# A step with a mixture of 16,384 single-neuron experts on one core: expert products in fp32 instead of three split bf16 products, with the work between its stages dealt out anew

## The chip, the cores and the metric

The kernel runs on one core of one Trainium2 chip. TensorE (PE; its weight loads are told apart as PEld), VectorE (DVE), ScalarE (ACT) and GpSimd (POOL) each work through their own list of instructions in order, SyncE (SP) starts most DMAs, and semaphores join the lists. The metric is the device time of one execution in microseconds; less is better.

## What is computed

Two layers work on 640 tokens (128 of a context, 512 latent) of 1024 numbers: a gated recurrence in layer 0, attention in layer 1, and behind each a retrieval over 128 x 128 experts, on which the change lies. A token scores 128 + 128 keys in each of 8 heads, 16 experts a head are picked, and

```python
def _peer(x, w_q, sub_keys, u, v):
    q = (x @ w_q).reshape(T, PEER_HEADS, 2, PEER_DQ_HALF)
    s = jnp.einsum('thpd,hpnd->thpn', q, sub_keys, preferred_element_type=jnp.float32)
    s1, i1 = lax.top_k(s[:, :, 0], PEER_TOPK)
    s2, i2 = lax.top_k(s[:, :, 1], PEER_TOPK)
...
    best, pos = lax.top_k(cand, PEER_TOPK)
    eidx = jnp.take_along_axis(cidx, pos, axis=-1)
    gate = jax.nn.softmax(best, axis=-1)
...
        hb = jax.nn.gelu(jnp.einsum('tkd,td->tk', u[ib], xb), approximate=False)
        return jnp.einsum('tk,tkd->td', gb * hb, v[ib])
```

All inputs are fp32. After each sub-layer the result is added to the tokens with a gain that comes from a modulation of the conditioning vector.

## The kernel before

Five blocks of 128 tokens are treated in two ways. For the first three blocks (384 tokens, `TD`) every expert is computed for every token: 128 expert blocks (tiles) of 128 experts. A tile's hidden product is u (1024 x 128, 512 KB) times the 384 tokens in 8 steps of 128; its GELU is multiplied by a dense map of gates, and the output product adds gate x hidden times v (128 x 1024, 512 KB) to six banks that stay in PSUM over all 128 tiles. For the last two blocks (`NG`) the 128 picked rows of each token are fetched by indirect DMAs of 1 MB (u and v side by side), two of them a row pair: 128 pairs a layer, each two dot products (L718), a product with the gate (L725) and two updates of a sum (L732) on DVE. A ring of 8 slots holds the rows; class `Gather`, L676 to L745.

Each tile's product was made of three bf16 products. u is split into a high part (ACT, a copy) and a low part (POOL or DVE, a subtraction), v and gate x hidden likewise, and the tokens once a layer (`h_hi`, `h_lo`); PE adds high x high, high x low and low x high.

Each layer passes four stages, and a stage starts when the one before it is done on all engines:

- `peer_scores`: queries and scores in fp32 on PE, top 16 on DVE.
- `peer_select`: DVE merges the candidates of five token blocks in three parts each, with row pairs between them: (2, 2, 4) behind the parts of the last four blocks, 32 in all. Beside it, class `EarlyHidden` computes hidden products of tiles ahead of time and stores them (192 KB each): 60 tiles in layer 0, 80 in layer 1. In layer 0 alone, class `Modulation` also makes the modulation of layer 1: 48 pieces, each a 512 KB load on SP's queue (L70, two buffers) and 8 products of 128 x 2 on PE (L77). `select_times` holds a table of durations; from it ACT, POOL and PE take at which tile they turn to an exponential, a transpose or a row pair.
- `peer_gates`: DVE builds one-hot maps for 8 tokens at a time, PE multiplies them (16 products with strided operands, 48 such units), ACT stores the gates. 24 more tiles and 24 row pairs lie between.
- `peer_experts`: hidden products of the tiles left over (44 and 24), gates and stored hidden values loaded, gate x hidden on DVE, output products of all 128 tiles on PE, and the remaining 72 row pairs.

What SP does in `peer_select` matters below. Its list is, for every tile m: the loads of the modulation pieces that PE will use before tile m (`pieces(m)`), then the load of u for tile m + 2, which waits until POOL has made the low part of the tile that was in that buffer (L772). PE's list is, for every tile m: the pieces up to `pieces(m)`, a transpose if one is due, then tile m. The lines:

```python
            for m in range(tiles):
                while mod and mod.loaded < pieces(m):
                    mod.sp(sp)
                eh.sp(sp, m + 2)
```

## Time and profile before

| | us |
|---|---|
| median of 3 runs | 5297.94 |
| the runs | 5285.31 to 5306.24 |
| the profiled execution, its own time | 5298.06 |
| its span, first to last instruction | 5295.9 |
| PE busy | 4338.5 (82%) |
| DVE busy | 3836.4 (72%) |
| POOL busy | 1769.8 (33%) |
| ACT busy | 1357.8 (26%) |
| mean DMA rate over the span | 207 GB/s |

A matmul in the profile lasts from its start to its modelled end, and neighbours overlap, so its pitch is read from one start to the next and the busy time of PE overstates its work. An fp32 matmul has two records, a bf16 matmul one. PEclk is the clock granted to TensorE: 1.00 is 2.4 GHz, 0.50 is 1.2 GHz, and a mean between tells how often it was at either. A group of rows names the line, the engine, the operation, output <- inputs, and behind the bar or in brackets how long the engine had been idle and what ended that.

### The profile page before, as it was taken

The page shows a single profiled execution, that of the slowest core. Times are in us where ns is not written, and L with a number is a line of the kernel's source. Part 1 is how long each engine was busy: PE and PEld are TensorE (multiplying, and loading weights), DVE is VectorE, ACT ScalarE, POOL GpSimd, SP SyncE. Part 2 cuts the span into 40 slices and gives each one's busy share as a digit, 9 for nine tenths or more (in the row PEclk, how much of TensorE's full clock was granted, in tenths as well). Part 3 has the DMA queues.
Part 4 walks back from the last instruction along what each step waited for, and adds up shares of the span by engine and source line. Part 5 has one row for each costly group of instructions (what it writes and reads, how often), then busy time and mean ns, then how long its engine had stood idle before and what let it go on. Part 6 is the DMA issues. An engine that isn't in the chain of part 4 may idle for free. (4 is left out here: it accounts for less than half of the span.)

```text
span 5295.9 us, 58699 instructions
## 1 busy us (share of the span) xinstructions
PE 4338.5 (82%) x20602; PEld 2557.4 (48%) x20718; DVE 3836.4 (72%) x6453; ACT 1357.8 (26%) x2049; POOL 1769.8 (33%) x960
## 2 busy tenths in 40 slices
PE   8999885988888987777878877997777997777777
PEld 8776663555554543433333455554434554333333
DVE  0155555477888877767998666268998886799997
ACT  0111010112223432222222245113222442222222
POOL 0000000005554323435765000005664333467774
PEclk9999997998887778999999989999897778899998
DMA  5101100128887777778997100116777777899995
GB/s 200 60 23 43 44 25 29 49 72 332 311 310 270 285 260 264 285 267 307 343 333 261 55 8 4 56 45 240 286 275 259 284 276 273 297 347 337 339 339 207
DMA packets 341223, 1098.56 MB, mean 207 GB/s; under 512 B 29424, under 2 KB 181104, under 8 KB 271984
## 3 DMA queue, kind: packets, MB, share of 16 engines
q0 software_dynamic: 73728, 536.90, 26.8%
q1 hardware_dynamic: 236720, 471.16, 26.0%
q10 hardware_dynamic: 30528, 87.31, 4.2%
q8 instruction: 142, 2.33, 0.2%
q14 instruction: 105, 0.86, 0.0%
HBM read 1004.03 MB, written 91.23 MB: 207 GB/s over the span
## 5 line engine op out<-in xcount | busy, mean ns | idle before, releaser
L785 POOL TENSOR_TENSOR eh_ulo_sl_p<-eh_ust_sl_p,eh_uhi_sl_p 128x1024 bf16<-128x1024 f32 x140 | 340.8, 2439 | 2054.1 <-ACT eh_uhi_sl_p L781 2052.8
L718 DVE CUSTOM_DVE_ANT_0 room_p<-room_p,hx_p 128x1024 f32<-128x1024 f32 x512 | 834.6, 1662 | 171.7 <-DMA room_p<-in_uv,ga_eidx_p 154.2
L1211 POOL TENSOR_TENSOR ex_vlo_p<-ex_vst_p,ex_vhi_p 128x1024 bf16<-128x1024 f32 x256 | 688.4, 2689 | 751.0 <-ACT ex_vhi_p L1236 745.3
L732 DVE SCALAR_TENSOR_TENSOR ga_acc_p<-room_p,ga_gw_p,ga_acc_p 128x1024 f32<-128x1024 f32 x504 | 762.3, 1553 | 21.4 <-issue 1.3
L706 POOL DMA_INDIRECT room_p<-in_uv,ga_eidx_p x512 | 632.7, 1236 | 418.6 <-DVEq L733 316.3
L1180 PE MATMUL ex_psF_p<-ex_vhi_p,ex_ghi_p 128*128 128x512 bf16 x1497 | 477.0, 400 | 250.5 <-DVE ex_glo_p L1257 247.9
L814 PE MATMUL eh_psH_sl_p<-h_hi_p,eh_uhi_sl_p 128*128 128x384 bf16 x1120 | 398.2, 356 | 158.8 <-POOL eh_ulo_sl_p L785 158.4
L1180 PE MATMUL ex_psF_p<-ex_vhi_p,ex_glo_p 128*128 128x512 bf16 x1498 | 473.5, 397 | 2.7 <-issue 0.9
L1180 PE MATMUL ex_psF_p<-ex_vlo_p,ex_ghi_p 128*128 128x512 bf16 x1497 | 473.4, 397 | 2.4 <-issue 0.4
L814 PE MATMUL eh_psH_sl_p<-h_lo_p,eh_uhi_sl_p 128*128 128x384 bf16 x1120 | 396.0, 354 | 0.0
L814 PE MATMUL eh_psH_sl_p<-h_hi_p,eh_ulo_sl_p 128*128 128x384 bf16 x1120 | 394.3, 352 | 0.0
L1180 PEld LDWEIGHTS ex_psF_p<-ex_vhi_p,ex_ghi_p 128*128 128x128 bf16 x1536 | 149.1, 102 | 461.2 <-DVE ex_glo_p L1257 289.9
L725 DVE TENSOR_TENSOR ga_gw_p<-ga_ge_p,ga_gsel_p 128x2 f32<-128x2 f32 x256 | 264.0, 1031 | 129.6 <-ACT ga_ge_p L744 106.8
L312 PE MATMUL rec_psA<-rec_hT,rec_wst 128*128 128x128 f32 (+1 forms) x1024 | 311.1, 451 | 47.7 <-DMA rec_wst<-in_rec_w_in 38.8
L814 PE MATMUL ex_psH_p<-h_hi_p,ex_uhi_p 128*128 128x384 bf16 x544 | 202.1, 371 | 172.5 <-DVE ex_ulo_p L1253 170.3
L1060 PE MATMUL gt_ps_p<-gt_ohh_p,gt_oh_p 128*128 128x128 bf16 x768 | 316.8, 413 | 27.5 <-DVEq L1048 27.5
L1236 ACT ACTIVATE ex_vhi_p<-ex_vst_p 128x1024 bf16<-128x1024 f32 x256 | 268.0, 1047 | 246.3 <-PE ex_psF_p L1180 233.1
L1061 PE MATMUL gt_ps_p<-gt_ohl_p,gt_oh_p 128*128 128x128 bf16 x768 | 317.6, 414 | 0.0
L594 PE MATMUL ps_psA_p<-room_p,ps_wst_p 128*128 128x128 f32 (+1 forms) x1024 | 286.2, 439 | 16.3 <-ACTq L137 16.3
L1257 DVE TENSOR_TENSOR ex_glo_p<-ex_gh_p,ex_ghi_p 128x384 bf16<-128x384 f32 x256 | 209.9, 820 | 80.0 <-ACT ex_ghi_p L1242 68.4
L1242 ACT ACTIVATE ex_ghi_p<-ex_gh_p 128x384 bf16<-128x384 f32 x256 | 132.7, 518 | 490.5 <-DVE ex_gh_p L1274 478.2
L1180 PEld LDWEIGHTS ex_psF_p<-ex_vlo_p,ex_ghi_p 128*128 128x128 bf16 x1536 | 156.6, 102 | 201.4 <-issue 35.5
(241 smaller groups left out, 7499.2 us busy)
## 6 DMA issues: line engine op xcount, KB each, us to landing
ex_vst_p<-in_uv SPq DMA_DIRECT2D x256, 512.0 KB, 6.6
eh_ust_sl_p<-in_uT SPq DMA_DIRECT2D x140, 512.0 KB, 4.7
gates<-gt_gs_p ACTq DMA_DIRECT2D x24, 2048.0 KB, 12.0
...
ex_ust_p<-in_uT SPq DMA_DIRECT2D x68, 512.0 KB, 5.3
...
ada_wst<-in_ada_w SPq DMA_DIRECT2D x48, 512.0 KB, 3.5
```

The source lines that it names most:

```text
L312: last = nc.tensor.matmul(out, lhs, rhs, start=(k == 0), stop=(k == KD - 1))
L594: last = nc.tensor.matmul(psA[s % 2][:, col], wst[s][:, k, :], hT[:, k, tok], start=(k == 0), stop=(k == KD - 1))
L706: self.nc.gpsimd.indirect_dma_start(self.slot[s % self.RING], None, self.uv, bass.IndirectOffsetOnAxis(self.eidx[:, s:s + 1], 0)).then_inc ...
L718: nc.vector.tensor_tensor_reduce(out=row, in0=row, in1=self.hx[:, s // W, :], scale=1.0, scalar=0.0, op0=ALU.mult, op1=ALU.add, accum_out= ...
L732: nc.vector.scalar_tensor_tensor(acc[:], row, self.gw[:, s:s + 1], acc[:], op0=ALU.mult, op1=ALU.add)
L785: self.nc.gpsimd.tensor_tensor(self.u_lo[m % 2][:], self.ust[m % 2][:], self.u_hi[m % 2][:], ALU.subtract).then_inc(self.ul, 1)
L814: last = nc.tensor.matmul(ps, a[:, k, :], b[:, k, :], start=(m == 0), stop=(m == len(prods) - 1))
L1060: nc.tensor.matmul(o, oh2[n % 3][:, :, x], ohh[n % 3][:, :, x], start=True, stop=False)
L1061: last = nc.tensor.matmul(o, oh2[n % 3][:, :, x], ohl[n % 3][:, :, x], start=False, stop=True)
L1180: last = nc.tensor.matmul(psF[:, t, x, :], a[n % 4][:, P * t:P * t + P], b[n % 3][:, BANK * x:BANK * x + BANK], start=(n == 0 and i == 0), ...
L1211: nc.gpsimd.tensor_tensor(v_lo[n % 3][:], vst[n % 3][:], v_hi[n % 3][:], ALU.subtract).then_inc(v_low, 1)
L1236: nc.scalar.activation(v_hi[n % 3][:], vst[n % 3][:], ACT.Copy).then_inc(v_high, 1)
```

## The change

The three-way split is gone. `hidden_products` and `output` multiply the fp32 u, v, gate x hidden and tokens (`hd`) directly: 8 products instead of 24 for a hidden tile, 6 instead of 18 for an output tile. With it go the copies of u, v and gate x hidden on ACT, the subtractions on POOL (u early, v) and DVE (u late, gate x hidden, tokens), and their buffers. Buffers of u are three instead of two, everywhere. In `EarlyHidden` the load of u for a tile waits for the hidden product that read the buffer (`hp`) where it waited for POOL's low part (`ul`), and PE waits for the load itself. POOL's lists hold the gathers alone, bounded by the ring. Gates are loaded for 8 tiles at a time instead of 4, and loads are issued two to four tiles ahead in `peer_experts`.

The work is also dealt out anew. Early tiles in `peer_select`: 46 and 64 (were 60 and 80). Row pairs there: (3, 3, 4) and (2, 2, 3) behind the parts, 40 and 28 in all (were 32 and 32). Row pairs in `peer_gates`: 20 (were 24). To `peer_experts` fall 58 and 40 hidden tiles (were 44 and 24) and 68 and 80 pairs (were 72 and 72). The table of durations is new.

```diff
     def sp(self, sp, m):
         if m >= self.tiles:
             return
-        if m >= 2:
-            sp.wait_ge(self.ul, m - 1)
-        sp.dma_start(self.ust[m % 2][:], self.uT[self.base + m]).then_inc(self.u_in[m % 2], 16)
-
...
+        if m >= self.DEPTH:
+            sp.wait_ge(self.hp, m - self.DEPTH + 1)
+        sp.dma_start(self.ust[m % self.DEPTH][:], self.uT[self.base + m]).then_inc(self.u_in[m % self.DEPTH], 16)
 
     def pe(self, pe, m):
-        pe.wait_ge(self.ul, m + 1)
+        pe.wait_ge(self.u_in[m % self.DEPTH], 16 * (m // self.DEPTH) + 16)
...
-        hidden_products(self.nc, self.psH[m % 2][:, 0:TD], self.u_hi[m % 2], self.u_lo[m % 2],
-                        self.h_hi, self.h_lo).then_inc(self.hp, 1)
+        hidden_products(self.nc, self.psH[m % 2][:, 0:TD], self.ust[m % self.DEPTH], self.hd).then_inc(self.hp, 1)
...
-def hidden_products(nc, ps, hi, lo, h_hi, h_lo):
-
-    prods = [(a, b, k) for k in range(KD) for a, b in ((hi, h_hi), (hi, h_lo), (lo, h_hi))]
-    for m, (a, b, k) in enumerate(prods):
-        last = nc.tensor.matmul(ps, a[:, k, :], b[:, k, :], start=(m == 0), stop=(m == len(prods) - 1))
+def hidden_products(nc, ps, u, hd):
+
+    for k in range(KD):
+        last = nc.tensor.matmul(ps, u[:, k, :], hd[:, k, :], start=(k == 0), stop=(k == KD - 1))
     return last
...
         @block.sync
         def _(sp):
-            for s in range(2):
+            for s in range(eh.DEPTH):
                 eh.sp(sp, s)
             if mod:
                 mod.start(sp)
             for m in range(tiles):
                 while mod and mod.loaded < pieces(m):
                     mod.sp(sp)
-                eh.sp(sp, m + 2)
+                eh.sp(sp, m + eh.DEPTH)
 
         @block.gpsimd
         def _(pool):
-            for m in range(tiles):
-                eh.take_low(pool, m)
-                if m * span >= row_at[0] * tiles:
-                    gather.issue(pool, passed(pair_at, m) + gather.RING // 2 - 1)
             gather.issue(pool, len(pair_at) + gather.RING // 2 - 1)
 
...
+            def up(n):
+                if n >= late:
+                    return
+                if n >= 3:
+                    sp.wait_ge(made, n - 2)
+                sp.dma_start(ust[n % 3][:], uT[n]).then_inc(u_in[n % 3], 16)
+
...
+            for n in range(2):
+                up(n)
+            gate(0)
+            for n in range(2):
+                stored(n)
...
+                gate(n + 4)
+                stored(n + 2)
                 if n >= 3:
-                    sp.wait_ge(v_low, n - 2)
+                    sp.wait_ge(added, n - 2)
                 sp.dma_start(vst[n % 3][:], uv[P * n:P * n + P, D:2 * D]).then_inc(v_in[n % 3], 16)
 
         @block.tensor
...
 
             def output(n):
-                pe.wait_ge(g_low, n + 1)
-                pe.wait_ge(v_low, n + 1)
-                prods = ((g_hi, v_hi), (g_hi, v_lo), (g_lo, v_hi))
+                pe.wait_ge(v_in[n % 3], 16 * (n // 3) + 16)
+                pe.wait_ge(gated, n + 1)
                 for t in range(ND):
-                    for i, (a, b) in enumerate(prods):
-                        for x in range(2):
-                            last = nc.tensor.matmul(psF[:, t, x, :], a[n % 4][:, P * t:P * t + P],
-                                                    b[n % 3][:, BANK * x:BANK * x + BANK],
-                                                    start=(n == 0 and i == 0), stop=(n == NK - 1 and i == 2))
+                    for x in range(2):
+                        last = nc.tensor.matmul(psF[:, t, x, :], gh[n % 3][:, P * t:P * t + P],
+                                                vst[n % 3][:, BANK * x:BANK * x + BANK],
+                                                start=(n == 0), stop=(n == NK - 1))
...
-                if n + 1 < late:
-                    hidden(n + 1)
-                if n >= 2:
-                    output(n - 2)
...
 
         @block.gpsimd
         def _(pool):
-            for n in range(NK):
-                pool.wait_ge(v_high, n + 1)
-                nc.gpsimd.tensor_tensor(v_lo[n % 3][:], vst[n % 3][:], v_hi[n % 3][:], ALU.subtract).then_inc(v_low, 1)
-                gather.issue(pool, begun + paired(max(n - 1, 0)) + ahead - 1)
+            gather.issue(pool, gather.PAIRS)
 
...
+                if n >= 3:
+                    dve.wait_ge(added, n - 2)
                 nc.vector.tensor_tensor(gh[n % 3][:].rearrange("p (b t) -> p b t", t=TB),
...
-    tiles = 60 if ada else 80
+    tiles, pairs = (46, (3, 3, 4)) if ada else (64, (2, 2, 3))
     late = NK - tiles - GATE_TILES
```

Where the order of instructions moves, three places matter. The semaphores' names below are those of earlier stages whose numbers are used again; `rec_st_ld` is `ul` before and `hp` after, and the one on the loads of pieces is `cols`.

SP's list at the start of layer 0's `peer_select`, before (L773 loads u, L70 a modulation piece):

```order
L773 DMA eh_ust0_sl_p0<-in_uT 128x1024
L773 DMA eh_ust1_sl_p0<-in_uT 128x1024
L64 DMA ada_bias_p0<-in_ada_b 128x96
L70 DMA ada_wst0_p0<-in_ada_w 128x1024
L773 DMA eh_ust0_sl_p0<-in_uT 128x1024 [waits rec_st_ld]
L70 DMA ada_wst1_p0<-in_ada_w 128x1024
L773 DMA eh_ust1_sl_p0<-in_uT 128x1024 [waits rec_st_ld]
L70 DMA ada_wst0_p0<-in_ada_w 128x1024 [waits ps_seen_p0]
L773 DMA eh_ust0_sl_p0<-in_uT 128x1024 [waits rec_st_ld]
```

and after:

```order
L767 DMA eh_ust0_sl_p0<-in_uT 128x1024
L767 DMA eh_ust1_sl_p0<-in_uT 128x1024
L767 DMA eh_ust2_sl_p0<-in_uT 128x1024
L64 DMA ada_bias_p0<-in_ada_b 128x96
L70 DMA ada_wst0_p0<-in_ada_w 128x1024
L70 DMA ada_wst1_p0<-in_ada_w 128x1024
L767 DMA eh_ust0_sl_p0<-in_uT 128x1024 [waits rec_st_ld]
L70 DMA ada_wst0_p0<-in_ada_w 128x1024 [waits ps_sfree_p0]
L767 DMA eh_ust1_sl_p0<-in_uT 128x1024 [waits rec_st_ld]
```

The load of u that a piece stands behind waited for POOL's low part of the tile before last, and now waits for a finished hidden product; the first piece that PE needs for tile 1 is the one behind the load with `ust0`, its second.

PE's list there, from the end of tile 0 to the start of tile 1, before:

```order
L814 MATMUL eh_psH0_sl_p0<-h_lo_p0,eh_uhi0_sl_p0 128x384
L814 MATMUL eh_psH0_sl_p0<-h_hi_p0,eh_ulo0_sl_p0 128x384
L77 MATMUL ada_ps_p0<-cond,ada_wst1_p0 128x2 [waits rec_fin]
L77 MATMUL ada_ps_p0<-cond,ada_wst1_p0 128x2 x7
L814 MATMUL eh_psH1_sl_p0<-h_hi_p0,eh_uhi1_sl_p0 128x384 [waits rec_st_ld]
L814 MATMUL eh_psH1_sl_p0<-h_lo_p0,eh_uhi1_sl_p0 128x384
```

and after, from the start of tile 0:

```order
L793 MATMUL eh_psH0_sl_p0<-hd_p0,eh_ust0_sl_p0 128x384 [waits rec_psb_read]
L793 MATMUL eh_psH0_sl_p0<-hd_p0,eh_ust0_sl_p0 128x384 x7
L77 MATMUL ada_ps_p0<-cond,ada_wst0_p0 128x2 [waits rec_otr]
L77 MATMUL ada_ps_p0<-cond,ada_wst0_p0 128x2 x7
L793 MATMUL eh_psH1_sl_p0<-hd_p0,eh_ust1_sl_p0 128x384 [waits rec_accr]
L793 MATMUL eh_psH1_sl_p0<-hd_p0,eh_ust1_sl_p0 128x384 x7
```

A tile is 8 products and no longer 24 (each fp32 product stands for two records of the profile), and the piece (`ada_wst`) still comes first in each tile.

PE's list in `peer_experts` of layer 1, the end of one output tile and the next hidden tile, before:

```order
L1180 MATMUL ex_psF_p1<-ex_vlo0_p1,ex_ghi0_p1 128x512 x2
L1180 MATMUL ex_psF_p1<-ex_vhi0_p1,ex_glo0_p1 128x512 x2
L1180 MATMUL ex_psF_p1<-ex_vhi0_p1,ex_ghi0_p1 128x512 x2
L1180 MATMUL ex_psF_p1<-ex_vlo0_p1,ex_ghi0_p1 128x512 x2
L1180 MATMUL ex_psF_p1<-ex_vhi0_p1,ex_glo0_p1 128x512 x2
L814 MATMUL ex_psH_p1<-h_hi_p1,ex_uhi1_p1 128x384 [waits rec_fin,rec_st_sv]
L814 MATMUL ex_psH_p1<-h_lo_p1,ex_uhi1_p1 128x384
```

and after, with the hidden product ahead of it:

```order
L793 MATMUL ex_psH_p1<-hd_p1,ex_ust2_p1 128x384 [waits rec_osr,rec_z]
L793 MATMUL ex_psH_p1<-hd_p1,ex_ust2_p1 128x384 x7
L1154 MATMUL ex_psF_p1<-ex_vst0_p1,ex_gh0_p1 128x512 [waits rec_otr,rec_zfree]
L1154 MATMUL ex_psF_p1<-ex_vst0_p1,ex_gh0_p1 128x512 x5
L793 MATMUL ex_psH_p1<-hd_p1,ex_ust0_p1 128x384 [waits rec_osr,ada_b_in_0]
```

The output product follows the hidden product two tiles ahead of it, where it was computed two tiles later than its gate, and waits for the load of v and the gate's product alone.

## Rows read from the trace of the kernel before

**Rows 1.** Busy us of each engine by stage (x instructions), PEclk, DMA share, GB/s.

```profile
1159.00:1625.00 466.00, 379.40 (x2217) 254.15 (x2217) 390.96 (x617) 113.60 (x171) 240.11 (x130) 0.84 0.81 303
1625.00:1958.00 333.00, 326.17 (x1344) 185.20 (x1344) 291.83 (x361) 135.97 (x120) 111.95 (x72) 0.74 0.76 278
1958.00:2931.00 973.00, 748.27 (x3338) 347.68 (x3400) 771.46 (x849) 262.35 (x420) 490.91 (x266) 0.91 0.79 286
3577.60:4062.00 484.40, 356.45 (x1929) 194.87 (x1929) 426.79 (x616) 143.86 (x211) 291.57 (x150) 0.90 0.76 271
4062.00:4400.00 338.00, 328.32 (x1344) 185.90 (x1344) 291.95 (x361) 135.92 (x120) 109.58 (x72) 0.74 0.75 274
4400.00:5296.00 896.00, 667.96 (x2866) 298.64 (x2920) 754.44 (x829) 239.20 (x379) 525.50 (x266) 0.91 0.84 305
...
4650.00:5200.00 550.00, 408.61 (x1663) 171.48 (x1696) 505.00 (x523) 149.71 (x236) 387.85 (x190) 0.93 0.93 339
```

**Rows 2.** Who waited for whom on PE: `peer_select`, layer 0, then layer 1.

```profile
PE ada_ps_p L77 <- DMA ada_wst_p<-in_ada_w: 62.8, 19, 18.2
...
PE eh_psH_sl_p L814 <- POOL eh_ulo_sl_p L785: 132.3, 56, 18.5
```

**Rows 3.** Timeline of DVE: start us, us, line, operation, shapes.

```profile
2603.13 1.22 DVE L718 CUSTOM_DVE_ANT_0 room_p<-room_p,hx_p 128x1024 f32<-128x1024 f32 x1
...
2604.27 3.15 DVE L718 CUSTOM_DVE_ANT_0 room_p<-room_p,hx_p 128x1024 f32<-128x1024 f32 x1
...
2619.15 0.16 DVE L725 TENSOR_TENSOR ga_gw_p<-ga_ge_p,ga_gsel_p 128x2 f32<-128x2 f32 x1
...
3577.81 2.29 DVE L933 TENSOR_TENSOR sl_cand_p<-vals_p 128x2048 f32<-128x2048 f32 x1 [1.04 <-PEq L550]
...
3615.22 2.29 DVE L933 TENSOR_TENSOR sl_cand_p<-vals_p 128x2048 f32<-128x2048 f32 x1
...
4196.76 2.48 DVE L732 SCALAR_TENSOR_TENSOR ga_acc_p<-room_p,ga_gw_p,ga_acc_p 128x1024 f32<-128x1024 f32 x2
```

**Rows 4.** fp32 products in `peer_scores`: timeline of PE, weight loads of the line.

```profile
1025.58 8.82 PE L594 MATMUL ps_psA_p<-room_p,ps_wst_p 128*128 128x128 f32 x32
1034.24 1.28 PE L603 MATMUL ps_psB_p<-ps_wst_p,ps_qT_p 128*128 128x128 f32 x10
...
L594 PEld LDWEIGHTS ps_psA_p<-room_p,ps_wst_p 128*128 128x128 f32 x1024 | 154.5, 194 | 127.9 <-issue 125.3 <-ACTq L137 2.5
```

**Rows 5.** One tile (L814) and the gate products behind it in `peer_gates`, PE.

```profile
4199.66 0.50 PE L814 MATMUL eh_psH_gt_p<-h_hi_p,eh_uhi_gt_p 128*128 128x384 bf16 x1
...
4204.39 0.33 PE L814 MATMUL eh_psH_gt_p<-h_hi_p,eh_uhi_gt_p 128*128 128x384 bf16 x1
4204.55 0.33 PE L814 MATMUL eh_psH_gt_p<-h_lo_p,eh_uhi_gt_p 128*128 128x384 bf16 x1
...
4205.85 0.39 PE L1060 MATMUL gt_ps_p<-gt_ohh_p,gt_oh_p 128*128 128x128 bf16 x1
...
4213.31 0.50 PE L814 MATMUL eh_psH_gt_p<-h_hi_p,eh_uhi_gt_p 128*128 128x384 bf16 x1
```

**Rows 6.** Layer 0's `peer_select` and its end: SP's issues (SPq) and PE.

```profile
1293.45 0.33 SPq L773 DMA_DIRECT2D eh_ust_sl_p<-in_uT  x1
1293.82 0.65 SPq L70 DMA_DIRECT2D ada_wst_p<-in_ada_w  x1
...
1301.28 3.57 PE L77 MATMUL ada_ps_p<-cond,ada_wst_p 128*128 128x2 f32 x16 [3.73 <-DMA ada_wst_p<-in_ada_w]
...
1363.21 1.84 PE L77 MATMUL ada_ps_p<-cond,ada_wst_p 128*128 128x2 f32 x16
...
1628.82 0.43 PE L1060 MATMUL gt_ps_p<-gt_ohh_p,gt_oh_p 128*128 128x128 bf16 x1 [12.62 <-DVEq L1048]
```

**Rows 7.** Issue to landing: pieces in layer 0's `peer_select`, v in 4650 to 5200.

```profile
DMA to landing us min/median/max: 4.4/5.6/14.2
...
ex_vst_p<-in_uv SPq DMA_DIRECT2D x93, 512.0 KB, 7.0
```

**Rows 8.** DMA from 1220 to 1260, the densest 40 us.

```profile
DMA packets 3344, 16.73 MB, mean 418 GB/s; under 512 B 355, under 2 KB 971, under 8 KB 1867
```

More of the change, by code:

```diff
@@ L807, in finish, with select_times, peer_select @@
             act.wait_ge(self.sv[s], 16 * ((self.tiles - s + 1) // 2))
[L810 to L814 removed]
+def hidden_products(nc, ps, u, hd):
+    for k in range(KD):
+        last = nc.tensor.matmul(ps, u[:, k, :], hd[:, k, :], start=(k == 0), stop=(k == KD - 1))
     return last
 SELECT_ORDER = list(range(ND, NT)) + list(range(ND))
[L819 to L826 removed]
+SELECT_PARTS = ((2.4, 2.8, 6.6), (2.8, 3.8), (1.8, 4.5, 4.5, 6.0))
+PAIR_TIME = 5.4
+def select_times(pairs):
+    t, ex, row, done = 0.0, [], [], []
     for o in range(NT):
         for j in range(3):
[L829 removed]
+            t += sum(SELECT_PARTS[j])
             if j == 1:
[L831 removed]
+                ex.append(t)
             if j == 2:
[L833 to L840 removed]
+                row.append(t)
+            for _ in range(pairs[j] if o > 0 else 0):
+                t += PAIR_TIME
+                done.append(t)
+    return t, ex, row, done
+def peer_select(nc, cst, vals, idxs, pk, gather, early, tiles, pairs, tag, ada=None):
     with nc.cleanup_on_exit(), ExitStack() as ctx:
@@ L998, in _ @@
                         third(o, t)
-                    for _ in range(SELECT_PAIRS[j] if o > 0 else 0):
+                    for _ in range(pairs[j] if o > 0 else 0):
                         gather.pair(dve)
@@ L1048, in _ @@
                 dve.drain().then_inc(oh, 1)
-                if n % per == per - 1:
+                while gather.paired < pairs + paired(n):
                     gather.pair(dve)
@@ L1067, in _ @@
         def _(pool):
-            for m in range(GATE_TILES):
-                eh.take_low(pool, m)
-                gather.issue(pool, pairs + m + ahead)
-            gather.issue(pool, pairs + GATE_TILES + ahead)
+            gather.issue(pool, pairs + GATE_PAIRS + ahead)
         @block.scalar
         def _(act):
-            for s in range(2):
-                eh.take_high(act, s)
             for n in range(NU):
@@ L1101, in _, with peer_experts @@
                 sp.wait_ge(sv[s], 16 * (NBL // 2))
-def peer_experts(nc, cst, modT, uT, uv, gates, hid, gather, late, h_hi, h_lo, tag):
-    J, TB = 4, 32
+def peer_experts(nc, cst, modT, uT, uv, gates, hid, gather, late, hd, tag):
+    J, TB = 8, 32
     with nc.cleanup_on_exit(), ExitStack() as ctx:
@@ L1278, in _ @@
                     gather.pair(dve)
-            low(NK - 1)
             dve.drain().then_inc(last_sum, 1)
@@ L1306, in peer @@
             idxs = c1.enter_context(nc.sbuf_tensor("idxs" + tag, [P, NT, 2 * PH, TK], F32))
-            peer_scores(nc, cst, modT, wqk, h_hi, h_lo, hx, room, vals, idxs, tag)
-            peer_select(nc, cst, vals, idxs, pk, gather, (uT, h_hi, h_lo, hid, late), tiles, tag, ada)
-        peer_gates(nc, cst, pk, gates, gather, (uT, h_hi, h_lo, hid, late + tiles), tag)
-        peer_experts(nc, cst, modT, uT, uv, gates, hid, gather, late, h_hi, h_lo, tag)
+            peer_scores(nc, cst, modT, wqk, hd, hx, room, vals, idxs, tag)
+            peer_select(nc, cst, vals, idxs, pk, gather, (uT, hd, hid, late), tiles, pairs, tag, ada)
+        peer_gates(nc, cst, pk, gates, gather, (uT, hd, hid, late + tiles), tag)
+        peer_experts(nc, cst, modT, uT, uv, gates, hid, gather, late, hd, tag)
 NQ, NKV = AH * HD // P, AKV * HD // P
```

160 lines of the change are left out of this document (48 added, 112 removed).

## The prediction

> **What bounds the kernel now.** I read the busy shares first (82% PE, 72% DVE, in the table of the profile above), then the table by stage [rows 1], since each stage has its own limit. In layer 1's `peer_select` (3577.6 to 4062) PE waits 132.3 us for POOL's low parts [rows 2]. In `peer_gates` PE is busy 326 of 333 us at a mean clock of 0.74 and is the bound. In the later part of `peer_experts` (4650 to 5200) DVE is busy 505 of 550 us and the DMA share is 0.93; that is 93 tiles, 5.9 us each [rows 1, 7].
>
> Why DVE is so full is seen in single instructions. A dot product of a row takes 1.22 us, and the next of the same kind 3.15 us [rows 3], in a stretch where POOL is busy 388 of 550 us [rows 1]. So POOL's subtractions and DVE's two-input operations hold each other up. A row pair takes 5.3 us undisturbed: 2 x 1.22 for the dots, 0.16 for the gate, 2.48 for two updates, some 0.2 between them [rows 3].
>
> In layer 0's `peer_select` (466 us) there is a third customer: PE has to wait for modulation pieces, 62.8 us in all [rows 2].
>
> **PE's new price.** Rows of fp32 are in the trace: 32 records, which are 16 products over 5120 columns, take 8.66 us from the first start to the start of the next group, at clock 1.00 and with one weight load a record hidden behind them [rows 4]. That is 0.541 us for 320 columns, so a hidden tile (8 x 384 columns) costs 5.2 us and an output tile (6 x 512) also 5.2 us. In bf16 the pitch is 0.16 us for 384 columns (4204.39 to 4204.55, [rows 5]), so by columns 0.216 for 512: 24 x 0.162 = 3.9 us and 18 x 0.216 = 3.9 us. PE's work grows by a third. DVE and POOL lose the splits and the collisions. In the stages that DVE or POOL bounded this pays until PE is the bound.
>
> **`peer_select`, layer 1 (now 484 us).** DVE: the first token block, without pairs, runs from 3577.81 to 3615.22, 37 us with some collisions in it [rows 3], so five take about 180; 28 pairs at 5.3 add 150: 330 us. PE: 64 x 5.2 = 333 us. The two run side by side, nearly level. With 6 us for the first load, 13 us between the last product and the next stage [rows 6], and 5 for mutual waits: 357 us, **127 less**. Ends: 340 and 385.
>
> **`peer_select`, layer 0 (now 466 us).** By work alone DVE needs 180 + 40 x 5.3 = 392 us, PE 46 x 5.2 + 48 x 1.84 = 327 us, and 19 us at the ends: 411, perhaps 425 with a DMA system that must then move 148 MB in that time. But SP's list decides. Before, the load of u for tile m + 2 waited for POOL's low part, done when PE *begins* tile m. Now the load for tile m + 3 waits for the hidden product of tile m, and the modulation piece that PE needs *first* in tile m + 1 stands behind it on the same queue. So it is asked for only when tile m has ended. The third buffer of u doesn't help: the load of u is early, the piece behind it is not. PE then stands idle for a whole load. 42 tiles are hit (`pieces` grows from tile 1 to tile 42).
>
> The price of one wait: SP's issue of u before it (0.37 us) and issue to landing of the piece, 4.4 us at least, 5.6 median, 14.2 at most [rows 7]. One whole case: u at 1293.45, piece at 1293.82, PE starts on it at 1301.28 [rows 6]. The queue will be less full than now, since a longer stage moves the same bytes; I take 5.7 us, ends 4.8 and 7.5. The pieces cost 1.84 us at 2.4 GHz and 3.57 at 1.2 GHz; after the idle 3.73 us before 1301.28 the slow level was granted, and 1363.21 shows the fast one [rows 6]. I take 2.7. The tile costs 5.2 at the fast level. In `peer_gates` each tile follows 7.5 us of thin work and ran 6.2 us where 3.9 would do [rows 5]: it began slow (records of 0.50 us against 0.33 later) and rose. Here each tile follows 8 us of idling and thin work, so I take the same 2.0 to 2.3 us on top: 7.2 (ends 5.2 and 8.5).
>
> Sum: 42 x 5.7 = 239, 48 x 2.7 = 130, 46 x 7.2 = 331, ends 19: **719 us, 253 more**. Lowest: 202 + 88 + 239 + 19 = 548 (+82). Highest: 315 + 171 + 391 + 19 = 896 (+430). Behind PE wait ACT, which takes its GELU of a tile in between, and through the exponentials and the GELUs of the pairs DVE. None of them gives time back, DVE has 392 us of work in 719.
>
> **`peer_gates` (now 333 and 338 us).** PE stays the bound: 32 gate products of 0.233 us between two tiles (4205.85 to 4213.31, 7.46 us, [rows 5]) don't change, tiles go from 6.2 us to 5.2 at best, 10.4 if all ran at 1.2 GHz; DVE has 48 x 3 + 20 x 5.3 = 250 us. The longer tiles give PE more dense work, so I take 6.6 us: +10 us each, ends -20 and +60.
>
> **`peer_experts`, layer 0 (now 973 us).** PE: 58 x 10.4 + 70 x 5.2 = 967 us, against DVE's 68 x 5.3 + 128 x 0.55 = 431. So PE becomes the bound with DVE half idle. Start 12 us, end 16 us, and 7 us for waits: 1002, **+29** (ends +15 and +60).
>
> **`peer_experts`, layer 1 (now 896 us).** PE: 40 x 10.4 = 416, then 88 tiles. In one of these PE needs 5.2 us, while the DMAs carry 0.52 MB of v, 0.2 of hidden values, 0.2 of gates and half a row pair (1.05): 1.96 MB, 379 GB/s. The highest rate over 40 us is 418 GB/s [rows 8], which would fit; the late stretch now holds 339 [rows 1], which would give 5.8 us. Loads of v there take 7.0 us [rows 7] and the ring allows 10.4. I take 5.5: 484 us. With 12 at the start and 26 at the end 938, **+42** (ends +15 and +75).
>
> `peer_scores` loses one subtraction on DVE while DVE waits for its first scores: 0. The rest of the program is untouched.
>
> **The sum**, against the profiled execution's own 5298 us (0.1 us off the median): 5298 + 253 + 20 + 29 - 127 + 42 = **5515 us**, 4.1% slower.
>
> **Rival 1: the pieces come in time, and the kernel is faster.** If SP's wait ended early enough for the pieces to be hidden, layer 0's `peer_select` would take 425 us (-41) and the sum would be 5298 - 41 + 20 + 29 - 127 + 42 = 5221. It turns where the stage takes 466 + 36 = 502 us, since the other terms give -36: with pieces and tiles at the fast level a wait of (502 - 19 - 88 - 239) / 42 = 3.7 us a tile. Nothing shorter than 4.4 us from issue to landing is in the trace [rows 7], and PE's waits of now, with the request a tile earlier, already reach 3.73 us [rows 6]. Only if the release came ahead of the product's end could this be. Chance 0.08. In between, within 0.5% of before, 0.04.
>
> **Rival 2: every tile of layer 0's `peer_select` runs slow.** The pieces at 1301.28 went at the slow level from end to end [rows 6], and here every tile begins so. Then 42 x 6 + 48 x 3.57 + 46 x 10.4 + 19 = 920, and the total 5716 us. For it speaks that each cycle holds 6 us of nothing; against it that in `peer_gates` the clock rose within each tile [rows 5]. The Trainium skill (TensorE: Matmul & The Clock Gate, Loop structure matters more than you think) says that a loop which waits for a DMA before every matmul runs cold. By that rule it is this rival; the rows show a rise within a tile of this length. Chance 0.08.
>
> **Rival 3: fp32 weight loads show.** A weight load of fp32 takes as long as 128 columns; if it weren't hidden, each of 28 records a tile would cost 0.1 us more, some 700 us over the kernel. Rows 4 have as many loads as products and the pitch of the columns alone. Chance below 0.02, within the forecast's rest.
>
> **How the numbers follow.** The forecast's case has 0.80. Its lowest sum, with the low end of the large term and the others as they are, is 5298 + 82 - 36, about 5350; its highest 5298 + 430 - 36, about 5690. Rival 1 and what lies between it and 5350 (0.12) and rival 2 (0.08) are left out. Faster by over 0.5% (about what a measurement can tell from no change): 0.08; within: 0.04; slower: 0.88.
>
> **What would show it.** In the profile after: PE idle before the modulation products (L77) with the DMA named, 42 times some 5.7 us, where the whole is 62.8 now; a `peer_select` of 700 us in layer 0 and of 357 in layer 1; dot products at 1.22 us throughout; PE without gaps in `peer_experts`, 10.4 us a tile pair, and DVE about half busy. I am wrong if the waits before L77 stay under 3 us, if fp32 records have a larger pitch than 0.33 us for 384 columns at 2.4 GHz, or if PE has gaps for v in the late stretch.

## The result, and the profile after

The changed kernel takes 5600.93 us in the median (5600.4 to 5610.05), the kernel before on the same chip 5296.28: a ratio of 1.058, 95% interval 1.0556 to 1.0604. The forecast was 5515 us, in a range of 5350 to 5690. The direction and the range held; the profiled execution (5600.8 us, span 5598.8) is 86 us over the forecast.

The table by stage shows where. Its columns are those of [rows 1]: start and end, length, busy us of PE, PE weight loads, DVE, ACT and POOL, then PEclk, DMA share and GB/s. First layer 0's `peer_select`, `peer_gates` and `peer_experts`, then the same of layer 1.

```profile
1163.00:1956.00 793.00, 516.04 (x1513) 351.69 (x1513) 360.34 (x673) 46.66 (x105) 121.00 (x86) 0.70 0.52 187
1956.00:2289.00 333.00, 327.74 (x1152) 197.53 (x1152) 226.08 (x333) 110.95 (x92) 47.41 (x40) 0.86 0.69 254
2289.00:3298.00 1009.00, 975.62 (x2505) 476.78 (x2505) 421.46 (x650) 41.10 (x131) 130.75 (x130) 0.98 0.75 272
3944.00:4291.00 347.00, 334.17 (x1033) 196.38 (x1033) 299.82 (x588) 54.26 (x111) 87.01 (x62) 0.98 0.85 321
4291.00:4624.00 333.00, 327.88 (x1152) 197.70 (x1152) 226.05 (x333) 110.84 (x92) 47.75 (x40) 0.86 0.68 252
4624.00:5599.00 975.00, 894.45 (x2216) 425.29 (x2216) 480.39 (x733) 34.42 (x123) 158.26 (x154) 0.96 0.83 303
```

| stage | before | forecast | after | off by |
|---|---|---|---|---|
| `peer_select`, layer 0 | 466 | 719 | 793 | +74 |
| `peer_gates`, both layers | 671 | 691 | 666 | -25 |
| `peer_experts`, layer 0 | 973 | 1002 | 1009 | +7 |
| `peer_select`, layer 1 | 484 | 357 | 347 | -10 |
| `peer_experts`, layer 1 | 896 | 938 | 975 | +37 |

In layer 0's `peer_select` PE is busy 516 of 793 us, all other engines less than half, and the DMA share fell from 0.81 to 0.52: none of them is busy throughout. What ends PE's waits there is what ended 62.8 us of them in [rows 2]. The wait of the modulation products, how long each record of them lasts, and how long a piece takes from issue to landing, in the answers for PE's waits and for that tile:

```profile
PE ada_ps_p L77 <- DMA ada_wst_p<-in_ada_w: 275.8, 43, 19.2
```

```profile
L77 PE MATMUL ada_ps_p<-cond,ada_wst_p x768: 352/353/374, 1171.2 to 1920.1; 128*128 128x2 f32 x192
...
DMA to landing us min/median/max: 5.0/5.2/11.7
```

One turn of the loop, PE's and then SP's timeline (start us, length us, engine and line, in brackets the idle time before):

```profile
1404.36 3.57 PE L77 MATMUL ada_ps_p<-cond,ada_wst_p 128*128 128x2 f32 x16 [5.61 <-DMA ada_wst_p<-in_ada_w]
1407.80 8.01 PE L793 MATMUL eh_psH_sl_p<-hd_p,eh_ust_sl_p 128*128 128x384 f32 x16
```

```profile
1415.84 0.33 SPq L767 DMA_DIRECT2D eh_ust_sl_p<-in_uT  x1
1416.21 0.43 SPq L70 DMA_DIRECT2D ada_wst_p<-in_ada_w  x1
1433.76 0.33 SPq L767 DMA_DIRECT2D eh_ust_sl_p<-in_uT  x1
```

The tile ends at 1415.81; 0.03 us later SP issues u, and then the piece that PE is already waiting for. This turn takes 17.92 us from issue to issue. The 42 turns from the first such issue (1184.94) to the one behind the last piece (1928.08) take 743 of the 793 us, 17.7 each. This is the chain of the prediction, link by link.

DVE did what was expected of it. All dots and gate products now take their short time, where [rows 3] had 3.15 us beside 1.22 (grouped rows of the whole span: count, then busy us and mean ns of one):

```profile
L715 DVE CUSTOM_DVE_ANT_0 room_p<-room_p,hx_p 128x1024 f32<-128x1024 f32 x512 | 606.1, 1221 | 21.8 <-issue 15.1 <-DMA room_p<-in_uv,ga_eidx_p 5.8
L1216 DVE TENSOR_TENSOR ex_gh_p<-ex_est_p,ex_gst_p 128x384 f32<-128x384 f32 x158 | 88.2, 558 | 479.1 <-PE ex_psF_p L1154 382.7 <-DMA ex_est_p<-hidden 85.9 <-issue 10.5
L722 DVE TENSOR_TENSOR ga_gw_p<-ga_ge_p,ga_gsel_p 128x2 f32<-128x2 f32 x256 | 41.2, 161 | 558.0 <-ACT ga_ge_p L741 533.7
```

### The profile page after: what moved, and what is told of

It reads as the page before. It is cut to its first block and busy times, and to the rows that moved or that the text cites. A ratio compares the mean times of both kernels' runs of the same rounds, so it can differ in the third digit from the quotient of the medians.

```text
span 5598.8 us, 49433 instructions
## 1 busy us (share of the span) xinstructions
PE 4912.9 (88%) x17134; PEld 2940.1 (53%) x17134; DVE 2916.7 (52%) x6127; ACT 724.5 (13%) x1281; POOL 592.4 (11%) x516
## 5 line engine op out<-in xcount | busy, mean ns | idle before, releaser
L1154 PE MATMUL ex_psF_p<-ex_vst_p,ex_gh_p 128*128 128x512 f32 x3072 | 1361.7, 601 | 68.7 <-DMA ex_vst_p<-in_uv 68.7
L1154 PEld LDWEIGHTS ex_psF_p<-ex_vst_p,ex_gh_p 128*128 128x128 f32 x3072 | 591.2, 193 | 803.8 <-issue 696.0
L793 PE MATMUL eh_psH_sl_p<-hd_p,eh_ust_sl_p 128*128 128x384 f32 x1760 | 683.2, 555 | 15.0 <-DMA eh_ust_sl_p<-in_uT 15.0
L715 DVE CUSTOM_DVE_ANT_0 room_p<-room_p,hx_p 128x1024 f32<-128x1024 f32 x512 | 606.1, 1221 | 21.8 <-issue 15.1
L793 PE MATMUL ex_psH_p<-hd_p,ex_ust_p 128*128 128x384 f32 x1568 | 527.1, 490 | 20.5 <-DMA ex_ust_p<-in_uT 20.5
L793 PEld LDWEIGHTS eh_psH_sl_p<-hd_p,eh_ust_sl_p 128*128 128x128 f32 x1760 | 383.7, 221 | 288.8 <-issue 95.0
L793 PEld LDWEIGHTS ex_psH_p<-hd_p,ex_ust_p 128*128 128x128 f32 x1568 | 300.7, 192 | 251.6 <-issue 49.4
L77 PE MATMUL ada_ps_p<-cond,ada_wst_p 128*128 128x2 f32 x768 | 170.8, 354 | 275.8 <-DMA ada_wst_p<-in_ada_w 275.8
L722 DVE TENSOR_TENSOR ga_gw_p<-ga_ge_p,ga_gsel_p 128x2 f32<-128x2 f32 x256 | 41.2, 161 | 558.0 <-ACT ga_ge_p L741 533.7
L793 PE MATMUL eh_psH_gt_p<-hd_p,eh_ust_gt_p 128*128 128x384 f32 x768 | 305.1, 558 | 0.0
L1054 ACT ACTIVATE gt_gs_p<-gt_ps_p 128x1024 f32<-128x1024 f32 x96 | 193.2, 2013 | 248.5 <-PE gt_ps_p L1034 248.5
## 6 DMA issues: line engine op xcount, KB each, us to landing
ex_gst_p<-gates SPq DMA_DIRECT2D x32, 1536.0 KB, 15.4
```

The costliest lines, as they stand in the source:

```text
L77: last = self.nc.tensor.matmul(self.ps[:, n, :], self.wst[n % self.depth][:, k, :], self.cst.cond[:, k, :], start=(k == 0), stop=(k == KD ...
L715: nc.vector.tensor_tensor_reduce(out=row, in0=row, in1=self.hx[:, s // W, :], scale=1.0, scalar=0.0, op0=ALU.mult, op1=ALU.add, accum_out= ...
L793: last = nc.tensor.matmul(ps, u[:, k, :], hd[:, k, :], start=(k == 0), stop=(k == KD - 1))
L1054: nc.scalar.activation(gs[b % 2][:, :, TI * q:TI * q + TI].rearrange("p j t -> p t j"), ps[n % 3][:], ACT.Copy).then_inc(ev, 1)
L1154: last = nc.tensor.matmul(psF[:, t, x, :], gh[n % 3][:, P * t:P * t + P], vst[n % 3][:, BANK * x:BANK * x + BANK], start=(n == 0), stop=(n ...
```

## The experiments

Below, a stage is measured from its own first load of u to that of the next stage, and `peer_experts` from its first load of u to the last output product. Ratios are to the kernel before, run beside each experiment, with 95% intervals; its own median moves by 9 us between the groups of runs (5287 to 5296), so differences of that size between two experiments mean nothing. The old deal, v first and the subtractions have two runs each, the others four or more.

### Is it the order of SP's list?

The theory is the prediction's: the piece stands behind a load of u that waits for the tile in front of it. Two edits break that without changing any work. The first lets SP ask one tile earlier:

```diff
-                while mod and mod.loaded < pieces(m):
+                while mod and mod.loaded < pieces(m + 1):
```

> SP asks for the modulation pieces of tile m + 1 in its turn m (a tile earlier than in the changed kernel); nothing else moves. Theory A (the piece is asked for when PE needs it, behind the u load that waits for the finished tile): the piece has the pieces and the product of tile m, some 7 us, to land; PE's waits before L77 in layer 0's selection fall from 275.8 us (43 times 6.4) to under 60, the clock there rises from 0.70 to above 0.85, and the stage goes from 793 to 420 to 480 us, limited by DVE (392 us of work) and the DMAs (148 MB); total 5230 to 5290. Rival B (the DMA system is what is slow in this stage, whatever the order): waits and stage stay within 10% of 276 and 793 us, total about 5600. Rival C (the waits go, but the clock stays at the slow level because the tiles are paced by DVE with gaps): the stage is 550 to 600 us, total 5360 to 5410.

Measured: 5272.96 us, ratio 0.9962 (0.9947 to 0.9978), 328 us less than the changed kernel. The stage went from 793.1 to 471.6 us, every other stage stayed within 4 us. Rivals B and C are out; of theory A's smaller numbers two were missed (waits of 80.0 us, 20.0 of them the first load, where under 60 stood, and a clock of 0.83 where 0.85 stood). PE's waits and the stage's busy shares, then one turn:

```profile
PE ada_ps_p L77 <- DMA ada_wst_p<-in_ada_w: 80.0, 20, 20.0
```

```profile
1163.00:1630.00 467.00, 391.00 (x1513) 266.42 (x1513) 355.87 (x666) 45.37 (x104) 120.74 (x86) 0.83 0.82 314
```

```profile
1386.82 1.84 PE L77 MATMUL ada_ps_p<-cond,ada_wst_p 128*128 128x2 f32 x16
1388.89 5.33 PE L793 MATMUL eh_psH_sl_p<-hd_p,eh_ust_sl_p 128*128 128x384 f32 x16
```

In this turn a piece takes 1.84 us and a tile 5.33, where the turn above had 3.57 and 8.01. Over the stage the gain is smaller: PE was busy 112.5 us with the 48 pieces (before this edit 170.8) and 287.7 with the 46 tiles (349.8), since over a dozen pieces still took 3.57 us or more. Of the 322 us only 196 are waits (275.8 - 80.0); 125 are PE's own time (516.0 to 391.0 us for the same 1513 records), at a mean clock of 0.83 instead of 0.70, now that PE was no longer idle in every turn.

The second edit leaves SP alone and lets PE compute the pieces behind the tile instead of ahead of it:

```diff
             for m in range(tiles):
-                if mod:
-                    while mod.made < min(pieces(m), mod.loaded):
-                        mod.pe(pe)
...
                 eh.pe(pe, m)
+                if mod:
+                    while mod.made < min(pieces(m), mod.loaded):
+                        mod.pe(pe)
```

> SP's list stays as in the changed kernel; PE computes the modulation pieces of turn m behind tile m instead of ahead of it. The piece is asked for at the same moment as in the changed kernel, but PE has a tile (5.2 us at 2.4 GHz) to do before it needs it. Theory A: waits before L77 shrink by about a tile's time, from 6.4 us to 1 us each (40 to 60 us in all), the stage to 440 to 520 us, total 5250 to 5330, a little slower than with the earlier request. Rival B (DMA system slow): no change from 5601. Rival C (clock): waits small, but records of L77 stay at 0.35 us and the stage at 550 us or more.

Measured: 5271.3 us, ratio 0.9972 (0.9952 to 0.9992). The stage takes 459.4 us; stage, total and PE's waits lie in theory A's ranges:

```profile
PE ada_ps_p L77 <- DMA ada_wst_p<-in_ada_w: 55.9, 19, 6.3
```

Two edits on two engines, with one thing in common, give the same time. The cause of the loss in this stage is shown: the order in which a wait on SP and the request behind it stand to PE's use.

### What of the time is the new deal of tiles and pairs?

```diff
-    tiles, pairs = (46, (3, 3, 4)) if ada else (64, (2, 2, 3))
+    tiles, pairs = (60, (2, 2, 4)) if ada else (80, (2, 2, 4))
```

Here `GATE_PAIRS` goes back to 24 too.

> The changed kernel with the old numbers put back (60 and 80 early tiles, (2, 2, 4) pairs, 24 pairs in the gate stage); fp32 products as in the change. Theory A (what costs is TensorE's pace per tile and per piece waited for): 14 tiles more in select of layer 0 are 14 x 7.1 = 99 us and up to 5 waits of 6.4 us more = 32 us, 793 + 131 = 924 us; experts of layer 0 -73 us; select of layer 1 16 x 5.4 = 86 us more, 433 us; experts of layer 1 -85 us; in all 5601 + 59 = 5660 us, 5625 to 5680. Rival E (it is the new deal of tiles and pairs that costs the time, not the form of the products): near the kernel before, 5300 to 5400 us.

Measured: 5639.37 us (ratio 1.0659, 1.0625 to 1.0693), near theory A; rival E is out. By stage: `peer_select` 893.4 and 426.4 (were 793.1 and 347.0), `peer_experts` 910.5 and 893.1 (were 991.6 and 950.7). So the new deal saves 38 us of the changed kernel, and what remains, fp32 products with the order of loads that came with them, costs 349 us against the kernel before. The 38 us hold for the order of loads that the change has; what the deal is worth with the order mended was not run.

### Why did layer 1's experts take 37 us more than forecast?

In the late stretch (5050 to 5550, 993 records, 12 a tile) a tile took 6.0 us, not 5.5, and PE waited for v:

```profile
5050.00:5550.00 500.00, 445.55 (x993) 193.94 (x992) 240.94 (x359) 7.94 (x39) 76.03 (x72) 0.94 0.84 307
```

```profile
PE ex_psF_p L1154 <- DMA ex_vst_p<-in_uv: 54.5, 11, 8.7
```

The waits come about once in 8 tiles, which is how often the gates are loaded since the change (1.5 MB at once, 15.4 us in the median), and the slowest load of v took 18.9 us to land, where the median was 7.9 (5030 to 5490). SP's timeline of the changed kernel shows it; issues of v (L1137) that otherwise take 0.33 us stand behind the gates (L1116) and a stored tile (L1124):

```profile
5103.18 0.33 SPq L1137 DMA_DIRECT2D ex_vst_p<-in_uv  x1
5103.56 0.60 SPq L1116 DMA_DIRECT2D ex_gst_p<-gates  x1
5104.57 5.49 SPq L1124 DMA_DIRECT2D ex_est_p<-hidden  x1
5110.11 2.45 SPq L1137 DMA_DIRECT2D ex_vst_p<-in_uv  x1
```

The first edit puts the gates back to 4 tiles a load, as the kernel before had them:

```diff
-    J, TB = 8, 32
+    J, TB = 4, 32
```

> In the expert stage gates are loaded for 4 tiles at a time (768 KB) as before, not for 8 (1536 KB); all else as in the changed kernel. Theory D (PE's waits for v in the late part of layer 1, 54.5 us in 500 and once in 8 tiles, come from the v load that stands behind the 1.5 MB of gates on SP's queue): with half the load ahead of it the v load lands within its 10 us and the waits fall below 20 us in the same stretch; expert stage of layer 1 from 975 to 925 to 945 us, of layer 0 from 1009 to about 1000; total 5550 to 5570. Rival E (the DMAs are simply full there, 307 GB/s with mixed packets): the same bytes in smaller packets don't help, waits stay at 50 us or grow, total 5600 to 5620.

Measured: 5526.89 us, 74 us less than the changed kernel (ratio 1.0443, 1.0406 to 1.048) and 23 us below theory D's range; rival E is out. `peer_experts` went from 991.6 to 975.7 us in layer 0 and from 950.7 to 887.8 in layer 1. The same wait over the same window (5030 to 5490), and a stretch of the late tiles, PEclk 1.00 where the changed kernel had 0.94 from 5050 to 5550:

```profile
PE ex_psF_p L1154 <- DMA ex_vst_p<-in_uv: 8.4, 10, 2.5
```

```profile
5050.00:5490.00 440.00, 431.61 (x996) 188.90 (x995) 237.47 (x353) 7.72 (x38) 73.94 (x70) 1.00 0.94 344
```

12 records make a tile, so 996 in 440 us are 5.30 us a tile, at 344 GB/s: the DMAs could carry the 5.5 us a tile that the prediction had allowed. The gain is larger than the waits for v: over the run they fell from 68.7 to 14.9 us, a fall of 54; that the other 20 us are the risen clock is likely, not shown by itself.

The second edit keeps 8 tiles a load and moves the load of v ahead of those of the gates and the stored tile:

```diff
                 up(n + 2)
-                gate(n + 4)
-                stored(n + 2)
                 if n >= 3:
                     sp.wait_ge(added, n - 2)
                 sp.dma_start(vst[n % 3][:], uv[P * n:P * n + P, D:2 * D]).then_inc(v_in[n % 3], 16)
+                gate(n + 4)
+                stored(n + 2)
```

> In SP's list of the expert stage the load of v comes before the loads of gates and of stored hidden values of the same turn; gates still for 8 tiles. Theory D: the v load no longer has gates of its own turn ahead of it, only the next turn's v has, which gets 5 us more; waits for v in the late part of layer 1 fall from 54.5 us to under 30, total 5560 to 5590. Rival E (DMAs full): no change. Rival F (the stored hidden values, now issued behind v, come late instead and DVE's product with the gates becomes what PE waits for): waits of PE move from v to L1216, total the same or up to 30 us more.

Measured: 5586.29 us, 15 us less (ratio 1.0558, 1.051 to 1.0606, which overlaps the changed kernel's interval, so the time alone does not show a gain). In the profile the stage fell from 950.7 to 932.5 us, and in the same window PE still waits for v:

```profile
PE ex_psF_p L1154 <- DMA ex_vst_p<-in_uv: 37.5, 9, 4.6
```

That is 17 us of waits less, where theory D had expected to get under 30. So the place in the list is the smaller part (17 us of these waits, against 46 in the first edit), and the size of the load the larger: by the list, the next v stands behind the same 1.5 MB. DVE's waits for the stored hidden values rose from 64.2 to 109.5 us in this window, but PE did not wait for them, so rival F is out.

### Were the long VectorE instructions GpSimd's doing?

The kernel runs dummy subtractions again, two on GpSimd behind the rows of each pair:

```diff
-            gather.issue(pool, gather.PAIRS)
+            for i in range(begun, gather.PAIRS):
+                gather.issue(pool, i + 1)
+                for _ in range(2):
+                    nc.gpsimd.tensor_tensor(junk[:], junk_in, junk_in, ALU.subtract)
+                    pool.drain()
```

> In the expert stages GpSimd makes again subtractions of the kernel before's size, two of 128 x 1024 for each pair of rows, into a buffer that nobody reads; nothing else is changed. In the kernel before the same row product on VectorE took 1.22 us alone and up to 3.15 us; in the changed kernel every one takes 1.22 us. Theory (the long ones were those that ran beside GpSimd's subtractions): the mean of the row products in the expert stages rises from 1.22 us to 1.5 to 3.2 us, while the time stays within 15 us of 5601, since TensorE paces these stages. Rival (the long ones came of the bf16 copies or of something else that went): all stay at 1.22 us.

Measured: 5834.64 us (ratio 1.1028), 234 us slower than the changed kernel, and the dots' mean is 1.251 us (1.271 in the expert stages). Both numbers miss what was expected. The mechanism can still be read, in the other instructions of DVE (grouped rows, then DVE's and POOL's timelines):

```profile
L722 DVE TENSOR_TENSOR ga_gw_p<-ga_ge_p,ga_gsel_p 128x2 f32<-128x2 f32 x256 | 230.7, 901 | 560.7 <-ACT ga_ge_p L741 536.4
L1221 DVE TENSOR_TENSOR ex_gh_p<-ex_est_p,ex_gst_p 128x384 f32<-128x384 f32 x158 | 190.2, 1232 | 109.9 <-PE ex_psF_p L1155 95.9 <-issue 12.8 <-DMA ex_est_p<-hidden 1.0
```

```profile
5303.53 1.23 DVE L715 CUSTOM_DVE_ANT_0 room_p<-room_p,hx_p 128x1024 f32<-128x1024 f32 x1 [2.37 <-DMA room_p<-in_uv,ga_eidx_p]
5304.68 0.08 DVE L715 DVE_READ_ACCUMULATOR2_ANT ga_h_p<- 128x1 f32 x1
5304.88 1.64 DVE L722 TENSOR_TENSOR ga_gw_p<-ga_ge_p,ga_gsel_p 128x2 f32<-128x2 f32 x1
...
5309.27 3.03 DVE L1221 TENSOR_TENSOR ex_gh_p<-ex_est_p,ex_gst_p 128x384 f32<-128x384 f32 x2 [0.19 <-issue]
```

```profile
5303.72 2.79 POOL L1186 TENSOR_TENSOR ex_junk_p<-hx_p 128x1024 bf16<-128x1024 f32 x1 [5.32 <-issue]
...
5317.31 2.79 POOL L1186 TENSOR_TENSOR ex_junk_p<-hx_p 128x1024 bf16<-128x1024 f32 x1 [5.43 <-issue]
```

A product of two numbers a partition takes 1.64 us, instead of 0.16, when it starts inside a subtraction, and ends with it (5304.88 + 1.64 = 5306.52; 5303.72 + 2.79 = 5306.51). The mean of the products of gates with stored hidden values doubles from 558 to 1232 ns. The dot at 5303.53, which had begun before the subtraction, keeps its 1.23 us, and the subtraction is the one that takes 2.79 us rather than 1.90.

The overlaps in time of every dot with a subtraction settle the theory. In the kernel before, 235 of the 512 dots met one: 107 had begun ahead of it and took 1.22 us, and 128 began inside it and took 2.98 in the mean, up to 4.41; they ended 1.08 us behind the subtraction. The other 277 took 1.22. Here 142 met one, but only 7 began inside it (2.91 us); of the 135 ahead of it all but one kept 1.22 or 1.23. So the long dots were those that began inside a subtraction, and the mean hardly moved because few did here. Which of the two began first does not explain every case: 55 gate products began 0.08 to 0.35 us ahead of a subtraction by these times and took 2.56 us in the mean all the same.

The 234 us have another cause, which the experiment brought in: the subtractions stand on the queue that issues the rows, and a pair now takes POOL 13.6 us (5303.72 to 5317.31). Of these it is busy 7.05; 5.43 it is idle before the pair's first subtraction, ended by nothing that the profile names. Layer 1 has 80 pairs there: 80 x 13.6 = 1087 us, above the 951 of the stage, which took 1160.7. Layer 0 has 68: 924 us, below its 992; it took 1013.9, and for these 22 us the sum gives no reason. The chain from POOL to PE is in the waits of the whole run: DVE, which takes its list in order, waited 605.3 us for rows (5.8 in the changed kernel), and PE then waited for DVE and for v:

```profile
L715 DVE CUSTOM_DVE_ANT_0 room_p<-room_p,hx_p 128x1024 f32<-128x1024 f32 x512 | 630.4, 1251 | 621.3 <-DMA room_p<-in_uv,ga_eidx_p 605.3 <-issue 15.1
L1155 PE MATMUL ex_psF_p<-ex_vst_p,ex_gh_p 128*128 128x512 f32 x3072 | 1431.0, 623 | 227.7 <-DMA ex_vst_p<-in_uv 114.2 <-DVE ex_gh_p L1221 113.3
```

### Both mends together, and a better deal

```diff
-                while mod and mod.loaded < pieces(m):
+                while mod and mod.loaded < pieces(m + 1):
...
-    J, TB = 8, 32
+    J, TB = 4, 32
```

> Both single edits together: ada pieces asked for one tile earlier, and the gate values loaded 4 expert blocks at a time. Alone they gave 5601 - 5273 = 328 us and 5601 - 5527 = 74 us. Theory (the two losses lie in different stages, select of layer 0 and the expert stages, and add up): 5601 - 328 - 74 = 5199 us, 5190 to 5210; select of layer 0 about 467 us and the late experts of layer 1 about 905 us. Rival (they overlap, since the earlier end of the one changes which pairs are left for the other): 5225 to 5260 us.

Measured: 5201.25 us, ratio 0.9829 (0.98 to 0.9858), 2 us from the sum. The two losses lie in different stages and add up.

With the pieces in time, `peer_select` of layer 0 takes 470 us at a DMA share of 0.82 and 316 GB/s, PE busy 390. The next kernel is this one with fewer tiles and pairs there:

```diff
-    tiles, pairs = (46, (3, 3, 4)) if ada else (64, (2, 2, 3))
+    tiles, pairs = (42, (2, 2, 2)) if ada else (64, (2, 2, 3))
```

> The kernel of the two edits together, and in layer 0's selection 42 early tiles instead of 46 and (2, 2, 2) pairs instead of (3, 3, 4). Theory P (the stage of 467 us is bound by its tiles and by what it loads, so that 4 tiles fewer take 4 x 467/46 = 40 us off it and put 4 x 5.3 = 21 us on the experts, whose VectorE has room for the pairs that are moved there): 5199 - 20 = 5180 us. Rival Q (the 48 pieces pace the stage, 80 us of whose 467 are TensorE's waits for them, so that it does not shorten): 5199 + 21 = 5220 us.

Measured: 5143.66 us, ratio 0.9724 (0.9698 to 0.975). Better than theory P: the stage took 388.8 us, 82 less, and `peer_experts` of layer 0 20 more. By theory P's own sum four tiles are worth 40 us, not 82; that is what the next kernel asks, which keeps the 46 tiles and takes the (2, 2, 2) pairs.

> As the kernel of the two edits together (5201 us), with (2, 2, 2) pairs in layer 0's selection and its 46 early tiles kept. With 42 tiles and these pairs the time was 5144 us and the stage 383 us instead of 470. In the stage 86 rows were issued with the old pairs and 54 with the fewer, 1 MB each, and it moved 316 GB/s x 470 us = 149 MB before and 288 x 383 = 110 MB then. Theory B (the stage was paced by what it loads; 32 MB of rows that go elsewhere are worth 32 / 0.316 = 101 us at most): the pairs alone bring most of it, stage 395 to 420 us, and since the 4 tiles cost the experts 21 us, in all 5125 to 5155 us. Rival T (4 tiles fewer, and their share of pieces, brought it): stage 450 to 470 us, in all 5180 to 5200 us.

Measured: 5161.96 us, ratio 0.9754 (0.973 to 0.9777), 7 us above theory B's range and 18 below rival T's. The stage took 419.2 us: 51 of the 82 us came of the pairs, 31 of the tiles. The busy shares over the stage, first with all pairs (1160 to 1630), then with the fewer pairs (1163 to 1580), then with 42 tiles too (1162 to 1545):

```profile
1160.00:1630.00 470.00, 389.61 (x1513) 267.50 (x1513) 359.94 (x674) 45.85 (x105) 120.76 (x86) 0.83 0.82 316
```

```profile
1163.00:1580.00 417.00, 374.87 (x1513) 254.05 (x1513) 280.21 (x563) 44.01 (x89) 75.44 (x54) 0.87 0.76 275
```

```profile
1162.00:1545.00 383.00, 350.40 (x1449) 242.67 (x1449) 279.90 (x561) 42.06 (x85) 75.00 (x54) 0.87 0.77 288
```

With 32 rows of 1 MB less, PE's waits for pieces fell from 79.2 us to 46.3, and to 43.0 with fewer tiles; PE is then busy 91% of the window. Of the 51 us of the pairs 33 are thus waits for loads and 15 PE's own time (389.6 to 374.9 us for the same 1513 records, clock 0.83 to 0.87). The loads had paced the stage in part, and the pairs brought half of the 101 us that the bytes alone would allow; where the other half went was not settled. The edit also takes 80 us of work off DVE (359.9 to 279.9 busy). DVE had 110 us to spare in the stage, so this is the less likely cause, but no kernel took out the rows and left DVE the work.

Last, the kernel before with the one edit of the request (`pieces(m + 1)`), its bf16 halves and its deal kept:

> The kernel before, with bf16 halves, old numbers of tiles and pairs and gate values 4 blocks at a time, and the one edit that its ada pieces too are asked for one tile earlier. Theory (its TensorE waits for halves made on GpSimd and VectorE and little for pieces: 62.8 us of waits before the ada products, 18.2 of them the first, 132 us in this stage before L814 for GpSimd's halves): at most 62.8 - 18.2 = 45 us off, and most of it given back to the halves, 5270 to 5295 us. Rival (the piece ahead is worth as much to it as to the changed kernel): its stage of 466 us would fall by 40 us or more, 5256 us or less, and less than 112 us would be left between it and the best kernel of the fp32 form (5144 us).

Measured: 5269.06 us, ratio 0.9959 (0.9931 to 0.9986), 1 us below the theory's range and 13 above the rival's. The expectation took 132 us of waits for halves from layer 1; in this stage the kernel before had 26.1. PE's waits in the stage, of this kernel:

```profile
PE eh_psH_sl_p L814 <- POOL eh_ulo_sl_p L785: 63.0, 24, 9.9
PE ada_ps_p L77 <- DMA ada_wst_p<-in_ada_w: 24.0, 3, 18.7
```

Against the kernel before, 39 us were taken off the pieces and 37 came back as waits for POOL. The stage still fell from 466.1 to 443.2 us, by PE's busy time (379.4 to 357.5 us for the same 2217 records, clock 0.84 to 0.87).

With both in order, the fp32 form (5201 us, or 5144 with its last deal) is 68 to 125 us ahead of the bf16 form with the same request. That is the lead of the whole change, with its third buffer, earlier loads and deal; no kernel runs fp32 products with the mended order on the old deal, or bf16 products on a new one, so the share of the products alone is not shown. What is shown is where the change lost: by the order and the size of its loads, 400 of its 5601 us.

## Why the prediction was right, and where it was off

- **SP's list, right.** The piece stands behind a wait for the tile ahead of its use; 42 hits, as forecast. Both edits of the order showed it. Rival 1, which needed a release ahead of the product's end, is out: it came 0.03 us behind it.
- **The price of a wait, 5.7 us, was 6.1.** 275.8 us less the first of 19.2 are 256.6 for 42. The median wait is 5.6 us: 5.2 from issue to landing, 0.37 for the issue of u ahead of it, and PE starts 0.04 us behind the landing. The mean is higher by a tail: 8 of the 42 waits were over 6.5 us, up to 12.1. +18 us.
- **The pieces, 2.7 us, were 3.57, every one.** This is the most mis-sized term: 48 x 3.57 = 171 us where 130 stood, +41. I had taken a value between two levels seen in [rows 6], where the level followed the idle time before it (3.73 us of it at 1301.28). Here every group of pieces follows over 5 us of idling, so the slow row was the one to take. The Trainium skill (TensorE: Matmul & The Clock Gate, Loop structure matters more than you think) says that a loop which waits for a DMA before each matmul runs cold; for the pieces the trace agrees (352 to 374 ns for all 768 records), for the tiles it doesn't, or rival 2 would have come.
- **The tile, 7.2 us, was 7.5** as the rest of the stage: 793 - 257 - 171 - 22 (8 before the first piece, 12 behind the last tile, 2 of transposes), over 46. It begins slow and rises within itself (records of 0.99 to 0.49 us), as the tiles of [rows 5] did. +12 us, and the ends +3.
- **`peer_gates`, +10 us each, was 0 and -5.** The mis-sized term is the tile: 24 of them took 148 us from start to start, 6.2 each, where 6.6 stood and the kernel before had 147. The gate products kept their price (413 ns in the mean, 0.23 us from one to the next, in both kernels), although the mean clock went from 0.74 [rows 1] to 0.86.
- **`peer_experts`, layer 0: 1009 against 1002.** PE took over as the bound, at 5.2 us a product and without gaps from 2300 to 2880; behind that it waited 14.3 us for v. This step held.
- **`peer_select`, layer 1: 347 against 357.** PE is busy 334 us of it, and 333 had been worked out for its 64 tiles from [rows 4]: the price of fp32 held.
- **`peer_experts`, layer 1: 975 against 938.** The step that failed asked for a mean rate (379 GB/s of 418, [rows 8]) and not for the order on the queue. The gates of 8 tiles at once, which the diff shows and I had not costed, hold v up every eighth tile. "PE has gaps for v in the late stretch" stood among what would make me wrong; it had them, 54.5 us, and the stage was 37 us over.
- **The sum was helped by luck.** Three stages came out 118 us over and the others 35 us under, which leaves 83; the rest of the program adds 3.
